# Output and down projection once per block in quarters of 256 features, and the first 16 weight casts two per input tile

## The chip, the cores and the metric

One Trainium2 chip. The same program runs on 8 cores, each with its own data: core c takes one half of the 16 blocks of prompt sequence c // 2 and four of the 32 sample sequences. No core waits for another. The metric is device time in microseconds, that of the slowest core.

## The reference

One layer of a hybrid block, cut to what matters here. The attention and the recurrent part give each position 1024 mixed features (512 and 512), `w_out` brings them back, and a gated feed forward with a short convolution follows:

```python
x = x + jnp.concatenate([o_mla, o_rg], axis=-1) @ w_out          # (.., 1024) @ (1024, 1024)
up = rmsnorm(x, norm_ffn_g) @ w_ffn_up                             # (.., 5632)
upc, new_ff_buf = causal_dwconv(up, ff_buf, w_ffn_conv, b_ffn_conv)
x = x + (jax.nn.gelu(upc[..., :FF_DIM]) * upc[..., FF_DIM:]) @ w_ffn_down   # FF_DIM = 2816
y = rmsnorm(x, final_norm_g)
```

Prompts are 4 x 8192 positions, samples 32 x 16 with a cache of 2048 positions.

## The kernel before, in words

**Blocks and threads.** A block is 512 positions, four tiles of 128. A core goes over 16 blocks for keys and values (threads X, K, R: normalise, `W_IN` at L975, the recurrent part L1473 to L1498) and owns every second of them, k = 0 to 7. For an owned block there are queries (Q), attention (S for the scores L1558, L1559 and the exponentials L1569, V for L1625, L1626, O for the division, L1580 to L1608) and F, the part that the change rewrites. The attention of block k grows with k. The sample sequences have threads of their own (D at the start, E at the end).

**The order.** Every thread is a Python generator per engine. Each `yield` gives a priority, about the block number; F of block k has k + 1.02 to k + 1.99, so that it runs beside the attention of block k + 1. `plan` (L212) runs all generators on a stand-in with costs for instructions and DMA (`RATE`, L209), takes at each moment the ready piece of lowest priority, and writes down one fixed order per engine. The program is then issued in that order with semaphores. An engine, and SP's and POOL's queues too, work strictly in this order: what stands behind a waiting instruction waits as well. The last owned block, k = 7, has no attention after it; only E runs beside its F.

**F, block k.** All weights were cast from f32 to bf16 in DRAM at the start by software DMA from POOL's queue (`W_gp`, L586): four casts of 256 KB at each input tile t from 2 on, output projection first, then up, then down; a cast may be issued only when the one 16 before it has landed. F's tiles of 256 KB come from there through a ring of five buffers `WF` (`F_sp`, L1650), in the order in which `F_mm` uses them.

- Output projection (`F_mm`, L1797), in two halves `pr` of two tiles and two halves `n` of 512 features: 8 accumulations of 8 matmuls of 512 columns, one PSUM bank each. Each half `pr` reads all 8 weight tiles. `F_vec` L1747 adds the bank to the residual in `XM[0]` or `XM[1]`, which SP loaded from `xp` (L1663); `Fs_sp` L1688 stores the sum to `xm_s`; ScalarE squares it into the one buffer `XNF` (L1710), POOL makes the factor (L1728, L1731), VectorE scales (L1752), TensorE transposes (L1809), VectorE copies to `XN2T` (L1759). The second half loads its `XM` when the first half's is stored and scaled.
- Up projection (L1819), 22 pairs: ScalarE and VectorE do the convolution (L1863, L1879, L1884) and the gelu (L1894, L1915, L1900), POOL one product (L1907), and VectorE writes the gate product to `HT` (L1924).
- Down projection (L1838), again in halves `pr` and `n`, with 11 weight tiles each: 176 matmuls of 512 columns. `XM` is loaded back from `xm_s` (L1674), for the second half once y of the first is stored; L1770 adds, L1718 squares, L1775 scales, L1694 stores y.

The sample pass E does the same for 80 rows, with tiles `WR` (L2281, L2299, L2311). A feed forward convolution needs the two positions ahead of a block: they run through E as `HX2` (L1735), so E's up projection begins after the last block's output projection.

## Time and profile before

| what | before |
|---|---|
| three timed runs, median (lowest to highest) | 3225.49 us (3222.85 to 3564.43) |
| the profiled execution | 3208.65 us |
| its span on the slowest core (3187.6 to 3207.6 on the eight) | 3207.6 us |
| TensorE busy, of the span | 2663.3 us (83%) |
| ScalarE, VectorE, POOL busy | 2166.7, 1965.8, 713.8 us |
| DMA | 586.48 MB |

Times are microseconds. PE is TensorE's matmul, PEld its weight load, DVE VectorE, ACT ScalarE, POOL GpSimd, SP the queue that issues most DMAs. Matmuls are pipelined: a row's duration holds the latency, and the distance of two starts is the price. A wait is put down to what came last ahead of it.

### The profile page before, as it was taken

What the parts mean: (1) busy time and instruction counts of PE and PEld (TensorE: products, weight loads), DVE (VectorE), ACT (ScalarE), POOL (GpSimd) and SP (SyncE); (2) the same over time, 40 slices, a digit from 0 to 9 for tenths busy, and PEclk for the clock granted to TensorE, in tenths of its full rate; (3) what the DMA queues carried; (4) which work ended last, traced back from release to release, by engine and by line L of the source; (5) the groups of instructions that cost most, each with busy time, mean ns of one, the idle gap of its engine ahead of it and who ended that gap; (6) DMA issues with size and microseconds to landing.
All of it is one profiled execution on the core that took longest, in us unless ns stands there. A gap on an engine that the chain in (4) does not pass through costs nothing.

```text
span 3207.6 us, 54166 instructions; the slowest of 8 cores (3187.6 to 3207.6 us)
## 1 busy us (share of the span) xinstructions
PE 2663.3 (83%) x13539; PEld 1247.2 (39%) x13804; DVE 1965.8 (61%) x3203; ACT 2166.7 (68%) x3204; POOL 713.8 (22%) x1366
## 2 busy tenths in 40 slices
PE   3354668888898899989998999999997899995665
PEld 1222333444344444444444444444443344442332
DVE  3455569967876696568756665556653355513992
ACT  2354467757776877688867897699975788862441
POOL 5303232312221231122213111111201022100331
PEclk7777789999999999999998999999999999997898
DMA  9977775577567856786677556785557866675456
GB/s 167 154 126 129 144 174 151 159 230 216 169 191 212 246 147 188 215 229 183 181 225 213 165 151 189 215 247 157 167 154 187 235 149 155 184 203 183 146 167 209
DMA packets 379242, 586.48 MB, mean 183 GB/s; under 512 B 118288, under 2 KB 143696, under 8 KB 378240
## 3 DMA queue, kind: packets, MB, share of 16 engines
q1 hardware_dynamic: 361232, 554.06, 60.3%
q0 software_dynamic: 17712, 28.94, 7.4%
q8 instruction: 127, 2.08, 0.3%
q14 instruction: 171, 1.40, 0.1%
HBM read 546.69 MB, written 86.59 MB: 197 GB/s over the span
## 4 chain that ended last, share of the span: by engine, by line
PE 60%; DMA 10%; ACT 9%; issue 9%; DVE 7%; POOL 3%; SPq 1%; DVEq 0%; ACTq 0%; POOLq 0%; another core or an unknown queue 0%
PE PSA L1819 14%; PE PSA L1838 8%; PE PSA L1625 6%; PE PSA L1626 6%; PE PSA L1558 6%; PE PSA L1559 6%; ACT PT L1569 4%; PE PSA L1797 3%; DMA XT<-xp 3%; PE PSA L1473 3%; DMA kn_s<-KP 2%; DMA WF<-wdn_s 1%; DMA WF<-wout_s 1%; PE PSA L975 1%; PE PSA L1498 1%
## 5 line engine op out<-in xcount | busy, mean ns | idle before, releaser
L1569 ACT ACTIVATE PT<-PSA 128x1024 bf16<-128x1024 f32 (+2 forms) x1152 | 1106.6, 989 | 407.1 <-PE PSA L1559 386.7
L1819 PE MATMUL PSA<-XN2T,WF 128*128 128x512 bf16 x2751 | 671.3, 386 | 50.5 <-ACT RA L2131 25.2
L1625 PE MATMUL PSA<-PT,VS 128*128 128x512 bf16 (+1 forms) x1096 | 413.8, 379 | 98.1 <-ACT PT L1569 87.9
L1558 PE MATMUL PSA<-QT,KX 128*128 128x512 bf16 (+1 forms) x1117 | 421.8, 379 | 33.6 <-ACT PT L1569 28.1
L1626 PE MATMUL PSA<-PT,VS 128*128 128x512 bf16 (+2 forms) x1138 | 422.9, 372 | 10.6 <-ACT PT L1569 6.4
L1559 PE MATMUL PSA<-QT,KX 128*128 128x512 bf16 (+2 forms) x1135 | 422.6, 373 | 8.6 <-DVE XNT L641 5.8
L1819 PEld LDWEIGHTS PSA<-XN2T,WF 128*128 128x128 bf16 x2816 | 274.0, 99 | 385.2 <-issue 84.4
L1907 POOL TENSOR_TENSOR ACB<-ACB,ACA 128x512 f32<-128x512 f32 x176 | 244.9, 1391 | 721.8 <-DVE ACB L1884 721.6
L1838 PE MATMUL PSA<-WF,HT 128*128 128x512 bf16 x1376 | 343.5, 384 | 40.5 <-DMA WF<-wdn_s 35.0
L1625 PEld LDWEIGHTS PSA<-PT,VS 128*128 128x128 bf16 x1152 | 113.0, 98 | 299.4 <-issue 210.5
L1838 PEld LDWEIGHTS PSA<-WF,HT 128*128 128x128 bf16 x1408 | 136.6, 99 | 204.9 <-issue 56.4
L1558 PEld LDWEIGHTS PSA<-QT,KX 128*128 128x128 bf16 x1152 | 113.4, 98 | 186.4 <-issue 69.4
L1879 DVE SCALAR_TENSOR_TENSOR ACA<-PSA,CST,ACA 128x511 f32<-128x511 f32 x176 | 131.1, 745 | 78.2 <-ACT ACA L1863 75.9
L1473 PE MATMUL PSA<-XNT,WR 128*128 128x512 bf16 x498 | 133.9, 406 | 44.6 <-DMA WR<-wrgx_s 25.0
L1863 ACT ACTIVATE ACA<-PSA,CST 128x512 f32<-128x512 f32 x176 | 136.9, 778 | 47.6 <-PE PSA L1819 36.0
L1879 DVE SCALAR_TENSOR_TENSOR ACB<-PSA,CST,ACB 128x511 f32<-128x511 f32 x176 | 130.7, 743 | 62.6 <-ACT ACB L1863 60.3
L1863 ACT ACTIVATE ACB<-PSA,CST 128x512 f32<-128x512 f32 x176 | 136.5, 776 | 39.4 <-PE PSA L1819 34.0
L1559 PEld LDWEIGHTS PSA<-QT,KX 128*128 128x128 bf16 x1152 | 113.5, 99 | 121.2 <-issue 6.0
L1383 DVE SCALAR_TENSOR_TENSOR XC<-RX,CST,XC 128x512 f32<-128x512 f32 (+1 forms) x204 | 150.6, 738 | 11.6 <-DVE XC L1383 0.9
L1626 PEld LDWEIGHTS PSA<-PT,VS 128*128 128x128 bf16 x1152 | 113.2, 98 | 91.2 <-issue 3.4
L1924 DVE SCALAR_TENSOR_TENSOR HT<-GF,ACB 128x512 bf16<-128x512 f32 x176 | 120.9, 687 | 41.5 <-POOL ACB L1907 24.5
L1915 DVE SCALAR_TENSOR_TENSOR GF<-GF,ACA 128x512 f32<-128x512 f32 x176 | 129.1, 734 | 23.8 <-ACT GF L1894 23.4
(289 smaller groups left out, 4097.9 us busy)
## 6 DMA issues: line engine op xcount, KB each, us to landing
WF<-wup_s SPq DMA_DIRECT2D x352, 256.0 KB, 2.8
WF<-wdn_s SPq DMA_DIRECT2D x352, 256.0 KB, 4.0
VS<-vs_s SPq DMA_DIRECT2D x288, 256.0 KB, 4.0
KX<-kn_s SPq DMA_DIRECT2D x288, 128.0 KB, 3.5
KX<-kr_s SPq DMA_DIRECT2D x288, 128.0 KB, 3.7
XT<-xp SPq DMA_DIRECT2D x64, 512.0 KB, 6.5
WF<-wout_s SPq DMA_DIRECT2D x128, 256.0 KB, 6.6
WR<-wrgx_s SPq DMA_DIRECT2D x68, 256.0 KB, 5.4
```

The costliest lines, as they stand in the source:

```text
L1383: q.e.scalar_tensor_tensor(out=x, in0=r_x(c, b)[:, :, j:j + L], scalar=w[:, j:j + 1], in1=x, op0=ALU.mult, op1=ALU.add).then_inc(*R_dve.ma ...
L1473: i = q.e.matmul(PS[p][:, 0:N], WR[w % 3][:, k, :], xs[:, k, :], start=k == 0, stop=k == 7)
L1558: q.e.matmul(PSP[p][:, 0:n0], KX[i % 3][:, tt * 128:(tt + 1) * 128], QT[:, h, l0:512], start=True, stop=True)
L1559: q.e.matmul(PSP[p][:, n0:n0 + n1], KX[i % 3][:, (tt + 1) * 128:(tt + 2) * 128], QT[:, h, l1:512], start=True, stop=True).then_inc(*A_qk.m ...
L1569: q.e.activation(out=PT[m % 3][:, 0:n0 + n1], in_=PSP[banks.of("s", k, h, u)][:, 0:n0 + n1], func=AF.Exp, scale=SCALE).then_inc(*A_act.mar ...
L1625: q.e.matmul(PS[a][:, l0:512], VS[i % 3][:, tt, :], PT[m % 3][:, 0:n0], start=u == 0, stop=False)
L1626: q.e.matmul(PS[a][:, l1:512], VS[i % 3][:, tt + 1, :], PT[m % 3][:, n0:n0 + n1], start=False, stop=u == 4 * k + 3).then_inc(*A_av.mark("v ...
L1819: i = q.e.matmul(PS[p], WF[w % 5][:, c * 128:(c + 1) * 128], XN2T[:, c, :], start=c == 0, stop=c == 7)
L1838: i = q.e.matmul(PS[p], HT[:, 2 * c + x, tk], WF[w % 5][:, x * 512:(x + 1) * 512], start=c == 0 and x == 0, stop=c == 10 and x == 1)
L1863: i = q.e.activation(out=(ACB if isb else ACA)[j % 2][:], in_=PS[p], func=AF.Identity, scale=CST[:, C_FCW + ch * 3 + 2:C_FCW + ch * 3 + 3] ...
L1879: q.e.scalar_tensor_tensor(out=ac[:, 1:512], in0=PS[p][:, 0:511], scalar=CST[:, C_FCW + ch * 3 + 1:C_FCW + ch * 3 + 2], in1=ac[:, 1:512], ...
L1907: q.e.tensor_tensor(out=ACB[j % 2][:], in0=ACB[j % 2][:], in1=ACA[j % 2][:], op=ALU.mult).then_inc(*G_pool.mark("ab", k, j))
```

## The change

The output projection and the down projection run over all four tiles of the block at once, in quarters `n` of 256 features. Two tiles share a PSUM bank (256 columns each). Each weight tile then serves the whole block and is fetched once; the down projection's last tile of each quarter is half as large. The residual of four tiles has to be held: tiles 0 and 1 in `XM` to the end, tiles 2 and 3 in the memory of `HT` (first 8 rows) during the output projection and in that of `XN2T` during the down projection, with waits for it in SP, VectorE's `H_vec` and `F_vec`. Tile 1 is no longer stored to `xm_s`, tile 0 only with the two rows that E reads. The normalised tile has three buffers (`XNF` and the two of `GF`). Casts: the first 16 come two per input tile, from tile 2; the others four per tile from tile 10. `E` uses the same quarters. In the diff, `F_mm`'s and `F_vec`'s removed lines are left out (they stand above); the edits of E and of keys of waits (`"o", 1, 1, 3` to `"o", 3, 1`) are left out.

```diff
-    XM = [sb("XM%d" % i, [128, D], F32) for i in range(2)]
+    XMM = sb("XMM", [128, 2, D], F32)
+    XM = [XMM[:, i, :] for i in range(2)]
...
-    CASTS = ([("o", n_, c_) for n_ in range(2) for c_ in range(4)] +
+    CASTS = ([("o", n_, c_) for n_ in range(4) for c_ in range(2)] +
              [("u", j_, s_) for j_ in range(NPAIR) for s_ in range(2)] +
-             [("d", n_, c_) for n_ in range(2) for c_ in range(11)])
+             [("d", n_, c_) for n_ in range(4) for c_ in range(6)])
 
     def w_tile(kind, a, c, out, up, down):
         if kind == "u":
             return up[a, c].rearrange("p k n -> p (k n)")
-        return (out if kind == "o" else down)[a, :, 2 * c:2 * c + 2, :].rearrange("p a n -> p (a n)")
+        return (out if kind == "o" else down)[a, :, 4 * c:min(4 * c + 4, 22), :].rearrange("p a n -> p (a n)")
+
+    def w_len(kind, c):
+        return 512 if (kind, c) == ("d", 5) else 1024
 
     def W_gp(q):
         for i, x in enumerate(CASTS):
-            t = 2 + i // 4
+            t = 2 + i // 2 if i < 16 else 10 + (i - 16) // 4
...
-                        q.wait_ge(*F_pe.at("wf", WFI[k - 1, "o", 1, 1, h // 4]))
+                        q.wait_ge(*F_pe.at("wf", WFI[k - 1, "o", 3, 0]))
...
+    XHH = HT[:].rearrange("p a s -> p (a s)")[:, 0:4096].bitcast(F32).rearrange("p (a n) -> p a n", a=2)
+    XYY = XN2T[:].rearrange("p a s -> p (a s)").bitcast(F32).rearrange("p (a n) -> p a n", a=2)
+    NF = [XNF[:], GF[0][:].bitcast(BF16), GF[1][:].bitcast(BF16)]
+
+    def x_res(s):
+        return XM[s] if s < 2 else XHH[:, s - 2, :]
+
+    def y_res(s):
+        return XM[s] if s < 2 else XYY[:, s - 2, :]
...
     def F_sp(q):
         for i, x in enumerate(WFL):
-            k, kind = x[0], x[1]
-            if kind == "o" and x[3] == 0 and x[4] == 0:
-                for s2 in range(2):
-                    t = 4 * (2 * k + 1) + 2 * x[2] + s2
-                    if x[2]:
-                        q.wait_ge(*W_xm.at(k, s2))
-                        q.wait_ge(*F_dve.at("xf", k, s2))
-                    elif k:
-                        q.wait_ge(*W_y.at(k - 1, 2 + s2))
+            k, kind, a, c = x
+            if (kind, a, c) == ("o", 0, 0):
+                for s in range(4):
+                    t = 4 * (2 * k + 1) + s
+                    if s < 2:
+                        if k:
+                            q.wait_ge(*W_y.at(k - 1, s))
+                        else:
+                            q.wait_ge(*D_dve.at("xn"))
                     else:
-                        q.wait_ge(*D_dve.at("xn"))
-                    q.e.dma_start(out=XM[s2][:], in_=xp[t * 128:(t + 1) * 128, :]).then_inc(*L_xm.mark(k, "o", x[2], s2))
+                        q.wait_ge(*(F_pe.at("wf", WFI[k - 1, "d", 3, 5]) if k else D_pe.at("uk", 3)))
+                    q.e.dma_start(out=x_res(s), in_=xp[t * 128:(t + 1) * 128, :]).then_inc(*L_xm.mark(k, "o", s))
                     yield f_pri(*x) - 0.02
...
     def Fs_sp(q):
         for k in range(NOWN):
-            for s in range(4):
-                q.wait_ge(*F_dve.at("xo", k, s // 2, 1, s % 2))
-                q.e.dma_start(out=xm_s[k * 512 + s * 128:k * 512 + (s + 1) * 128, :], in_=XM[s % 2][:]
+            for s in (0, 2, 3):
+                n = 128 if s else 2
+                q.wait_ge(*F_dve.at("xo", k, 3, s // 2))
+                q.e.dma_start(out=xm_s[k * 512 + s * 128:k * 512 + s * 128 + n, :], in_=x_res(s)[0:n, :]
                               ).then_inc(*W_xm.mark(k, s))
-                yield f_pri(k, "o", s // 2, 1, 3)
+                yield f_pri(k, "o", 3, 1)
             for s in range(4):
                 p0 = 2 if s == 0 else 0
                 q.wait_ge(*F_dve.at("y", k, s))
-                q.e.dma_start(out=y_d[k * 512 + s * 128 + p0:k * 512 + (s + 1) * 128, :], in_=XM[s % 2][p0:128, :]
+                q.e.dma_start(out=y_d[k * 512 + s * 128 + p0:k * 512 + (s + 1) * 128, :], in_=y_res(s)[p0:128, :]
                               ).then_inc(*W_y.mark(k, s))
-                yield f_pri(k, "d", s // 2, 1, 10)
+                yield f_pri(k, "d", 3, 5)
...
     def F_scalar(q):
         q.wait_ge(*D_pe.at("xtr"))
         for k in range(NOWN):
+            if k:
+                q.wait_ge(*G_dve.at("h", k - 1, NPAIR - 1))
+                q.wait_ge(*F_act.at("ysq", k - 1, 3))
             for s in range(4):
-                if s or k:
-                    q.wait_ge(*F_pe.at("ft", k - (s == 0), (s - 1) % 4))
-                if s == 0 and k:
-                    q.wait_ge(*F_act.at("ysq", k - 1, 3))
-                q.wait_ge(*F_dve.at("xo", k, s // 2, 1, s % 2))
-                q.e.activation(out=XNF[:], in_=XM[s % 2][:], func=AF.Square,
-                               accum_out=STF[:, s % 4:s % 4 + 1]).then_inc(*F_act.mark("sq", k, s))
-                yield f_pri(k, "o", s // 2, 1, 3)
+                if s == 3:
+                    q.wait_ge(*F_pe.at("ft", k, 0))
+                q.wait_ge(*F_dve.at("xo", k, 3, s // 2))
+                q.e.activation(out=NF[s % 3], in_=x_res(s), func=AF.Square,
+                               accum_out=STF[:, s:s + 1]).then_inc(*F_act.mark("sq", k, s))
+                yield f_pri(k, "o", 3, 1)
             q.wait_ge(*F_pe.at("ft", k, 3))
+            q.wait_ge(*G_dve.at("h", k, NPAIR - 1))
             for s in range(4):
-                if s:
-                    q.wait_ge(*F_act.at("ysq", k, s - 1))
-                q.wait_ge(*F_dve.at("yo", k, s // 2, 1, s % 2))
-                q.e.activation(out=XNF[:], in_=XM[s % 2][:], func=AF.Square,
-                               accum_out=STF[:, s % 4:s % 4 + 1]).then_inc(*F_act.mark("ysq", k, s))
-                yield f_pri(k, "d", s // 2, 1, 10)
+                if s == 3:
+                    q.wait_ge(*F_act.at("ysq", k, 0))
+                q.wait_ge(*F_dve.at("yo", k, 3, s // 2))
+                q.e.activation(out=NF[s % 3], in_=y_res(s), func=AF.Square,
+                               accum_out=STF[:, s:s + 1]).then_inc(*F_act.mark("ysq", k, s))
+                yield f_pri(k, "d", 3, 5)
...
     def F_vec(q):
...
+            for n in range(4):
+                ns = slice(n * 256, (n + 1) * 256)
+                for pr in range(2):
+                    x = (XHH if pr else XMM)[:, :, ns]
+                    q.wait_ge(*L_xm.at(k, "o", 2 * pr))
+                    q.wait_ge(*L_xm.at(k, "o", 2 * pr + 1))
+                    q.wait_ge(*(F_pe.at("wf", WFI[k, "o", n, 1]) if pr else F_pe.at("o0", k, n)))
+                    q.e.tensor_tensor(out=x, in0=PS[banks.of("o", k, n, pr)].rearrange("p (a n) -> p a n", a=2), in1=x,
+                                      op=ALU.add).then_inc(*F_dve.mark("xo", k, n, pr))
+                    yield f_pri(k, "o", n, 1)
+            for s in range(5):
+                if s < 4:
                     q.wait_ge(*F_pool.at("r", k, s))
-                    q.e.tensor_scalar(out=XNF[:], in0=XM[s % 2][:], scalar1=STF[:, s:s + 1], scalar2=None,
+                    q.e.tensor_scalar(out=NF[s % 3], in0=x_res(s), scalar1=STF[:, s:s + 1], scalar2=None,
                                       op0=ALU.mult).then_inc(*F_dve.mark("xf", k, s))
-                    yield f_pri(k, "o", pr, 1, 3)
-                    q.wait_ge(*F_pe.at("ft", k, s))
+                    yield f_pri(k, "o", 3, 1)
...
+                if s:
+                    u = s - 1
+                    q.wait_ge(*F_pe.at("ft", k, u))
                     if k:
-                        q.wait_ge(*F_pe.at("wf", WFI[k - 1, "u", 21, 1]))
+                        q.wait_ge(*W_y.at(k - 1, 2))
+                        q.wait_ge(*W_y.at(k - 1, 3))
...
+            for n in range(4):
+                ns = slice(n * 256, (n + 1) * 256)
+                for pr in range(2):
+                    y = (XYY if pr else XMM)[:, :, ns]
+                    if pr:
+                        q.wait_ge(*L_xm.at(k, "d", 2))
+                        q.wait_ge(*L_xm.at(k, "d", 3))
+                    elif n == 0:
+                        q.wait_ge(*W_xm.at(k, 0))
+                    q.wait_ge(*(F_pe.at("wf", WFI[k, "d", n, 5]) if pr else F_pe.at("d0", k, n)))
+                    q.e.tensor_tensor(out=y, in0=PS[banks.of("dn", k, n, pr)].rearrange("p (a n) -> p a n", a=2), in1=y,
+                                      op=ALU.add).then_inc(*F_dve.mark("yo", k, n, pr))
+                    yield f_pri(k, "d", n, 5)
+            for s in range(4):
+                q.wait_ge(*F_pool.at("yr", k, s))
+                q.e.scalar_tensor_tensor(out=y_res(s), in0=y_res(s), scalar=STF[:, s:s + 1], in1=GFIN[:],
+                                         op0=ALU.mult, op1=ALU.mult).then_inc(*F_dve.mark("y", k, s))
+                yield f_pri(k, "d", 3, 5)
...
     def F_mm(q):
...
+            for n in range(4):
+                for c in range(2):
+                    w = WFI[k, "o", n, c]
+                    q.wait_ge(*L_wf.at(w))
+                    for pr in range(2):
+                        if c == 0:
+                            p = banks.take(q, ("o", k, n, pr), o, [(F_dve, ("xo", k, n, pr))])
+                        else:
+                            p = banks.of("o", k, n, pr)
+                        for x in range(4):
+                            for s in (2 * pr, 2 * pr + 1):
+                                tk = slice(s * 128, (s + 1) * 128)
+                                lhs = CATR[k % 2][:, x, tk] if c else OT[:, x, tk]
+                                i = q.e.matmul(PS[p][:, s % 2 * 256:s % 2 * 256 + 256], lhs,
+                                               WF[w % 5][:, x * 256:(x + 1) * 256], start=(c, x, s % 2) == (0, 0, 0),
+                                               stop=(c, x) == (1, 3), skip_group_check=True)
+                        if pr:
+                            i.then_inc(*F_pe.mark("wf", w))
+                        elif c:
+                            i.then_inc(*F_pe.mark("o0", k, n))
+                        yield f_pri(k, "o", n, c)
+            for s in range(4):
+                q.wait_ge(*F_dve.at("xf", k, s))
+                p = banks.take(q, ("ft", k, s), o, [(F_dve, ("x2", k, s))])
+                for c in range(8):
+                    i = q.e.transpose(PSB[p][:, c * 128:(c + 1) * 128], NF[s % 3][:, c * 128:(c + 1) * 128], IDB[:, :])
+                i.then_inc(*F_pe.mark("ft", k, s))
+                yield f_pri(k, "o", 3, 1)
...
+            for n in range(4):
+                for c in range(6):
+                    w = WFI[k, "d", n, c]
+                    js = range(4 * c, min(4 * c + 4, NPAIR))
+                    q.wait_ge(*L_wf.at(w))
+                    q.wait_ge(*G_dve.at("h", k, js[-1]))
+                    for pr in range(2):
+                        if c == 0:
+                            p = banks.take(q, ("dn", k, n, pr), o, [(F_dve, ("yo", k, n, pr))])
+                        else:
+                            p = banks.of("dn", k, n, pr)
+                        for j in js:
+                            for s in (2 * pr, 2 * pr + 1):
+                                i = q.e.matmul(PS[p][:, s % 2 * 256:s % 2 * 256 + 256], HT[:, j, s * 128:(s + 1) * 128],
+                                               WF[w % 5][:, j % 4 * 256:j % 4 * 256 + 256], start=(j, s % 2) == (0, 0),
+                                               stop=j == NPAIR - 1, skip_group_check=True)
+                        if pr:
+                            i.then_inc(*F_pe.mark("wf", w))
+                        elif c == 5:
+                            i.then_inc(*F_pe.mark("d0", k, n))
+                        yield f_pri(k, "d", n, c)
...
-            q.wait_ge(*(F_pe.at("wf", WFI[k - 1, "d", 1, 1, 10]) if k else D_pe.at("uk", 3)))
+            q.wait_ge(*(F_pe.at("wf", WFI[k - 1, "d", 3, 5]) if k else D_pe.at("uk", 3)))
+            if j < 8:
+                q.wait_ge(*W_xm.at(k, 2 + j // 4))
+                q.wait_ge(*F_dve.at("xf", k, 2 + j // 4))
...
-    def halves(a, k):
-        return np.ascontiguousarray(a.reshape(k, 128, 2, 512).transpose(2, 1, 0, 3))
+    def quarters(a, k):
+        return np.ascontiguousarray(a.reshape(k, 128, 4, 256).transpose(2, 1, 0, 3))
...
```

## Rows read from the trace of the kernel before

**Rows 1.** Page, part 2: busy tenths in 40 slices of the span.
```profile
PE   3354668888898899989998999999997899995665
...
DMA  9977775577567856786677556785557866675456
```
**Rows 2.** Busy time by stretch, core 2 (count of instructions in brackets); clock, DMA share, GB/s.
```profile
0.00:160.00 160.00, 57.50 (x364) 32.13 (x368) 61.37 (x107) 46.68 (x92) 71.43 (x168) 0.77 0.95 160
160.00:240.00 80.00, 41.60 (x176) 16.16 (x179) 40.74 (x68) 40.81 (x59) 6.67 (x16) 0.75 0.72 127
320.00:640.00 320.00, 242.61 (x1166) 111.81 (x1188) 246.72 (x380) 199.25 (x311) 100.57 (x183) 0.89 0.66 157
1840.00:2080.00 240.00, 232.50 (x1125) 107.98 (x1147) 136.08 (x203) 190.54 (x252) 37.80 (x58) 1.00 0.64 188
3000.00:3100.00 100.00, 64.60 (x401) 31.35 (x408) 94.44 (x253) 45.78 (x152) 33.00 (x77) 0.90 0.41 127
```
**Rows 3.** Waits of TensorE: whole span (two rows), then from 2904 us on.
```profile
PE PSA L1625 <- ACT PT L1569: 87.9, 111, 4.4
...
PE PSA L1838 <- DMA WF<-wdn_s: 35.0, 9, 20.2
...
PE PSA L1838 <- DMA WF<-wdn_s: 22.1, 4, 20.2
PE PSA L1797 <- DMA WF<-wout_s: 18.2, 6, 7.3
```
**Rows 4.** Page, parts 2, 3 and 6: bytes, the software queue, down tiles.
```profile
DMA packets 379242, 586.48 MB, mean 183 GB/s; under 512 B 118288, under 2 KB 143696, under 8 KB 378240
...
q0 software_dynamic: 17712, 28.94, 7.4%
...
WF<-wdn_s SPq DMA_DIRECT2D x352, 256.0 KB, 4.0
```
**Rows 5.** Prices of matmuls: timeline at 2562 us, chain, weight loads by line.
```profile
2562.77 0.61 PE L1083 MATMUL PSA<-CKVB,PTH 128*128 128x257 bf16 x4
2563.22 0.61 PE L1809 MATMUL PSA<-IDB,XNF 128*128 128x128 bf16 x8
2563.66 0.38 PE L1625 MATMUL PSA<-PT,VS 128*128 128x512 bf16 x1
...
884.38 3.45 PE PSA L1819 x16
...
L1838 PEld LDWEIGHTS PSA<-WF,HT 128*128 128x128 bf16 x1408 | 136.6, 99 | 204.9 <-issue 56.4
```
**Rows 6.** Timeline of the last block's output projection: start, duration, instruction.
```profile
2911.12 1.01 PE L1797 MATMUL PSA<-WF,OT 128*128 128x512 bf16 x2 [6.68 <-DMA WF<-wout_s]
...
2938.07 1.48 PE L1797 MATMUL PSA<-WF,OT 128*128 128x512 bf16 x3 [7.31 <-DMA WF<-wout_s]
...
2952.13 0.74 DVE L1752 TENSOR_SCALAR XNF<-XM,STS 128x1024 bf16<-128x1024 f32 x1
...
2953.74 1.23 DVE L1759 TENSOR_TENSOR XN2T<-PSA,CST 128x1024 bf16<-128x1024 bf16 x1 [0.86 <-PE PSA L1809]
...
2960.68 1.57 PE L1819 MATMUL PSA<-XN2T,WF 128*128 128x512 bf16 x5 [0.22 <-issue]
```
**Rows 7.** Timeline of the last block's down projection and the end.
```profile
3139.38 4.48 PE L1838 MATMUL PSA<-WF,HT 128*128 128x512 bf16 x20 [1.46 <-DVE HT L1924]
...
3164.04 0.35 SPq L1674 DMA_DIRECT2D XM<-xm_s  x1
...
3174.32 11.73 PE L1838 MATMUL PSA<-WF,HT 128*128 128x512 bf16 x39 [20.20 <-DMA WF<-wdn_s]
...
3197.59 1.29 DVE L1770 TENSOR_TENSOR XM<-PSA,XM 128x512 f32<-128x512 f32 x2 [8.44 <-PE PSA L1838]
3198.37 1.06 ACT L1718 ACTIVATE XNF<-XM 128x1024 bf16<-128x1024 f32 x1 [40.56 <-DVE XM L1770]
```
**Rows 8.** Timeline of the first blocks: the first casts, and a wait behind them.
```profile
45.47 2.04 POOL L592 DMA_DIRECT2D wout_s<-w_out  x4
...
89.45 0.58 ACT L741 CAST KP<-PSA 128x512 bf16<-128x512 f32 x1 [11.14 <-DMA kn_s<-KP]
```

207 lines of the change are left out of this document (64 added, 143 removed).

## The prediction

> **What bounds the kernel now.** The cores end within 0.7% of each other, so no core is held by another and one core's stages are enough. I read the page's 40 slices first [rows 1]. The reader is to see three parts: in the first fifth TensorE is half idle and the DMA engines are at their fullest; in the long middle TensorE stands at 8 to 9 tenths; in the last eighth it falls again. The busy time by stretch gives sizes [rows 2]: of the first 160 us TensorE works 57 while the DMA engines are as good as full; from 320 to 640 it works 243 of 320; from 1840 to 2080 it works 232.5 of 240. From 3000 to 3100 VectorE is the full one, 94.4 of 100.
>
> The waits of TensorE say what ends its idle time [rows 3]. The largest, 87.9 us, is for the exponentials of the attention, which the change leaves alone. Weights of the down projection cost 35.0 us over the whole span, one wait of them 20.2. From 2904 on, the last block after its attention, down weights cost 22.1 and output weights 18.2. So only 12.9 us of waits for down weights lie before: there the attention fills TensorE while weights come in. What fetching weights once can bring must be sought in the last block, and what the casts can bring in the first 250 us; the average DMA share is no measure of either.
>
> **Part 1: fewer weight tiles, narrower matmuls.** Per block the output projection fetches 8 tiles of 256 KB, not 16, and the down projection 24 (four of them half), not 44: over 8 blocks 224 fewer, where down alone has 352 now [rows 4]. In bytes that is 224 x 0.262 + 32 x 0.131 = 62.9 MB less, and per block two stores and two loads of 512 KB go, 16.8 MB: about 507 of 586.5 MB remain.
>
> The same columns go through TensorE in twice as many matmuls: 8 x (64 + 176) = 1920 of 512 columns become 3840 of 256. No long run of 256 columns stands in the trace, so I bound it. Sixteen matmuls of 512 take 3.45 us, 0.2156 each; four of 257 columns take 0.45 until the next starts, 0.1125 each; eight transposes of 128 columns 0.44, 0.055 each [rows 5]. Each has a weight load of its own. At 2.4 GHz 512 columns are 0.2133 and 128 are 0.0533, so about 2 ns per matmul are left over, and two halves pay that once more. I take 2.3 ns: 1920 x 2.3 = 4.4, say +4.5 us. Twice the 257 column row is 0.225, 9.4 ns more than one of 512: 18 us is the upper end, 2 the lower.
>
> A weight load takes 99 ns by itself [rows 5]. The Trainium skill (TensorE: Matmul & The Clock Gate, The mechanism) speaks against the change here: it says that a weight load overlaps running matmuls only where the two address different row groups. By that rule every added load would be paid in full. The 257 column matmuls stand 112.5 ns apart with a full load each, so the trace does not agree.
>
> Evictions keep their number and their 512 elements (two tiles of 256 side by side): nothing. The sample pass gets 60 more matmuls and 4 more adds, under 5 us, mostly beside the attention or VectorE's up work: nothing, at most 2.
>
> **Part 2: the last block's output projection.** Now [rows 6] its first matmul starts at 2911.12, at about half pace; input tiles and weights of the second half are issued only when the first half is stored and normalised, and TensorE stands 7.31 us for them; the first up matmul comes at 2960.68. So 49.6 us pass, though 64 matmuls take 13.8. After the change four input loads of 512 KB stand in SP's queue ahead of the first weight tile, not two: 1 MB more at the mean rate of 183 GB/s [rows 4] is 5.7 us, so the start is near 2917. From there 8 tiles in one stream (2 MB, 11 us) feed 128 matmuls (14 us, and 4 for the slow start): 2935. Then four tiles are normalised in a row. As now, some 3 us pass to the first transposes and 1 to their end; VectorE then takes 0.74 + 1.23 and a gap, 2.1 us, per tile [rows 6]: 2935 + 4 + 8.4 = 2947 or 2948. That is 12 us earlier, -12. Bounds: -20, if the first loads are not in the way, and +5, if they and the stores of the block before hold the weights up longer. The three buffers for the normalised tile, where there was one, are in this number; elsewhere the attention covers what they save.
>
> **Part 3: the last block's down projection.** Until the last gate product the up projection is bound by VectorE [rows 2], to which the change adds nothing. Then [rows 7]: at 3139.38 down matmul 40 of 176 starts. SP's queue waits for y's first two stores before it reloads XM (the first at 3164.04), the weight tiles stand behind that, and TensorE waits 20.20 us. After the wait 39 matmuls take 11.73 us, 0.30 each and not 0.2156, at a lower clock: 3.3 us more. The last ends at about 3197.4. Without this, 137 matmuls and 14 of the sample pass take 151 x 0.2156 = 32.6 and end at 3172. After the change the residuals of tiles 2 and 3 are loaded ahead of the first down tile and nothing is reloaded midway: 272 + 28 matmuls of 0.110 are 33.0, also 3172. That is 25 us less; but 19 weight tiles and the sample's last in 33 us ask for 180 GB/s, about the mean rate, so I leave 3 us to late tiles: -22. Bounds: -28 and 0 (the weights set the pace alone).
>
> The end: the last adds start at 3197.59 and the span ends 10.0 us later; two tiles were left to square, scale and store. After the change four are left. Two more squares, 1.06 [rows 7] and the read of the sum, 1.25 each, stand in line on ScalarE: +2.5, at most +5, at least 0.
>
> **Part 4: the casts.** Software DMA moved 28.94 MB in 7.4% of the span [rows 4]: 237 / 28.94 = 8.2 us per MB with all 16 engines, 2.15 per cast of 0.262 MB. Now 16 are issued at tiles 2 to 5, the first at 45.47 [rows 8], and 16 at tiles 6 to 9; after the change 8 and 8, so 17.2 us less DMA work in each of these stretches. ScalarE waits 11.14 us for a store of kn_s behind the first lot [rows 8]. Up to 160 us the DMA share is 0.95, so the first 17.2 count nearly whole: I take 14. From 160 to 240 it is 0.72 [rows 2]: half, 8. The casts taken away come later, at tiles 18 to 24: 28 where 10 were, 18 x 2.15 = 39 us more DMA work. Between 320 and 640 TensorE is busy to 3 quarters and the DMA share is 0.66, so there is room; I give back a tenth, 4. Sum -18. Bounds: -34 (all of both lots) and +10 (a quarter of the 39 is paid, nothing won).
>
> **Part 5: the seams in the middle.** Removed: at most 12.9 us of waits for down weights and a few for output weights; most of it, -8. Added: tiles 2 and 3 of the residual lie over HT and XN2T, so SP loads them only after the last down or up matmul, and the next weight tiles stand behind them, the attention's KX and VS too; HT's first 8 rows wait for two stores, which land long before the first gate product; OT's last part is waited for two matmuls earlier. Two loads (1 MB, 5.7 us) and a landing of 4.0 [rows 4] leave the block 9.7 us without weights, which the attention's own matmuls fill: I take 1 us per block, +8. Bounds of both: -13 and +40 (rival 3 takes more). Sum 0.
>
> **Sum.** -12 - 22 + 2.5 - 18 + 4.5 + 0 = -45. The profiled execution took 3208.65 us around a span of 3207.6; its sum is 3163.65. The timed runs have their median at 3225.49 and their lowest at 3222.85; with the profiled one these three have a mean of 3219.0. From that the forecast is 3219 - 45 = 3174 us, 1.6% under the median shown.
>
> **The rivals.** (1) Both ends give their upper bounds: -20 - 28 + 2.5 - 34 + 4.5 = -75, so 3144. For it: DMA fills the first 160 us. Against it: other waits stand in that chain too. (2) The casts are not on the path, or are paid back when they come later: without their 18 it is 3192. For it: from 320 to 640, just where they go, TensorE is idle for 77 us already. (3) Slower: the seams. In each block SP's queue stands for 9.7 us behind the last up matmul, and for the 1 MB more ahead of the output weights another 5.7: 15.4 a block, 123 in all at most. It turns the sign from 45 / 8 = 5.6 us per block on; at 10 per block it is 3174 + 80 = 3254. For it: the reload stopped TensorE for 20.20 us where nothing filled it. Against it: before 2904 such waits came to 12.9 us in seven blocks. (4) Weight loads are not hidden: 1920 x 0.099 = 190 us more, 3364; against it the rows of 257 and 128 columns. (5) The change does less than it says, since the planner writes a new order for all engines: a few us to either side, part of the forecast's case.
>
> **How the numbers follow.** Chances: the forecast's case 0.56, (1) 0.20, (2) 0.12, (3) 0.11, (4) 0.01. The range is 3130 to 3235: it leaves out what lies beyond (1) and the upper half of (3), with the spread between runs about 2 in 10. A measurement of this kernel tells about 2% from no change, 3161 to 3290. Faster by over 2%: (1) and a tenth of the forecast's case, 0.25. Slower by over 2%: a third of (3) and (4), 0.05. Within: 0.70.
>
> **What would show it.** Right: 507 MB moved; matmuls of 256 columns 0.109 to 0.113 us apart; no wait of over 5 us for wdn_s; in the last block some 31 us from its first output matmul to its first up matmul, and 12 to 13 from the last adds to the end; the store of kn_s behind the first casts shorter by half. Wrong: the last block's down matmuls end more than 40 us after its last gate product; TensorE under 225 of 240 us in the middle; new waits for XM or weights of over 5 us in every block; the first 320 us of the old course not shorter by 10.

## The result

The changed kernel takes 3124.28 us as the median of its runs (lowest 3107.56), the kernel before on the same chip 3225.74 (lowest 3222.85). The ratio is 0.965 with a 95% interval of 0.9625 to 0.9675: 3.5% faster, about 113 us, where the forecast was 45 us and "within 2%" had 0.70 of the chances. The result lies below the predicted range. (The ratio leaves out executions that a lower TensorE clock on one group of cores had disturbed, for both kernels.) The profiled execution took 3107.56 us, 101.1 less than the one before.

From the page of the changed kernel, the lines that answer to rows 1 and 4: span, busy times, the slices of TensorE and the DMA engines, bytes, the software queue, the down matmuls and the down tiles.

```profile
span 3106.5 us, 57238 instructions; the slowest of 8 cores (3077.7 to 3106.5 us)
...
PE 2652.8 (85%) x15504; PEld 1447.4 (47%) x15784; DVE 1978.0 (64%) x3207; ACT 2162.0 (70%) x3204; POOL 718.3 (23%) x1368
...
PE   3464777999899999999999999999999799997667
...
DMA  9758787567456665675557565575555866565545
...
DMA packets 342997, 507.04 MB, mean 163 GB/s; under 512 B 114272, under 2 KB 144800, under 8 KB 341984
...
q0 software_dynamic: 18000, 28.94, 7.5%
...
L1857 PE MATMUL PSA<-WF,HT 128*128 128x256 bf16 x2816 | 351.3, 274 | 9.4 <-DMA WF<-wdn_s 7.8
...
WF<-wdn_s SPq DMA_DIRECT2D x160, 256.0 KB, 3.5
```

The reader is to see that the first row of slices has changed where it was not expected to: of the eights among the nines from the eighth slice on [rows 1], all but one have become nines. The volume fell by 79.4 MB as worked out, and the casts moved the same 28.94 MB.

Busy time by stretch, core 6, in the columns of rows 2. The last of them is the up projection of the last block, 100 us earlier than in rows 2 since everything has moved.

```profile
0.00:160.00 160.00, 61.64 (x363) 32.96 (x368) 62.02 (x108) 46.87 (x92) 64.49 (x159) 0.78 0.88 159
160.00:240.00 80.00, 47.82 (x207) 21.15 (x211) 49.06 (x80) 44.71 (x67) 10.78 (x23) 0.77 0.57 117
320.00:640.00 320.00, 259.24 (x1438) 135.84 (x1463) 261.88 (x407) 208.97 (x326) 112.49 (x201) 0.93 0.71 160
...
2900.00:3000.00 100.00, 64.31 (x388) 30.70 (x393) 93.31 (x258) 45.24 (x153) 31.95 (x77) 0.87 0.42 129
```

The up stage is as it was, full on VectorE (93.31 against 94.44 [rows 2]). The first 240 us hold 10.4 us more TensorE work, and 320 to 640 holds 16.6 more.

### Where the 105 us are

To see more than the slowest core I took the matmul starts out of the traces of all eight cores, and give medians over the cores. A marks the last attention matmul of a block; "lost" is the length of a stretch less its matmuls at columns / 2.4 GHz + 2.3 ns each, so a narrower matmul doesn't count as lost time. The traces of two cores lack 2% of their matmuls (the slowest core's is one of them, before and after); all cores issue the same order, so I took the matmuls of a stretch from the six whole traces. Medians of parts don't add up exactly (3 us here).

```
stretch                                        lost before  lost after  change
start to A of block 1                             328.9       295.5     -33.4
A of block 1 to A of block 7 ("the middle")       209.8       173.3     -36.5
A of block 7 to the last block's first up matmul   39.8        22.6     -17.2
from there to its first down matmul                70.2        74.9      +4.7
its down projection, to the end                    41.2        16.5     -24.7
all matmuls at that price                        2508.4      2513.0      +4.6
end of the program                               3201.6      3096.0    -105.5
```

Each of these stretches is from one execution. Over its eight cores the middle's lost time goes from 206 to 217 us before and from 170 to 175 after.

The tail came as the forecast had it, and a little better. What it didn't have is the middle, where part 5 put zero, and some 16 us at the start that are not the casts'.

The tail in the trace: the timeline of the last block's output projection after, answering to rows 6, then of its last down matmuls and the end, answering to rows 7 (start, duration, instruction, wait).

```profile
2837.62 0.22 PE L1630 MATMUL PSA<-PT,VS 128*128 128x128 bf16 x1
2847.23 3.57 PE L1816 MATMUL PSA<-WF,OT 128*128 128x256 bf16 x16 [9.38 <-DMA WF<-wout_s]
2850.59 2.23 PE L1816 MATMUL PSA<-WF,CATR 128*128 128x256 bf16 x16
2852.66 1.91 PE L1816 MATMUL PSA<-WF,OT 128*128 128x256 bf16 x16
2854.41 1.91 PE L1816 MATMUL PSA<-WF,CATR 128*128 128x256 bf16 x16
...
2866.55 0.61 PE L1828 MATMUL PSA<-IDB,XNF 128*128 128x128 bf16 x8 [3.25 <-DVE XNF L1764]
...
2877.39 1.48 PE L1838 MATMUL PSA<-XN2T,WF 128*128 128x512 bf16 x3 [1.32 <-DMA WR<-wup_s]
```
```profile
3045.08 2.29 PE L1857 MATMUL PSA<-WF,HT 128*128 128x256 bf16 x10 [1.05 <-DVE GF L1936]
...
3078.66 9.55 PE L1857 MATMUL PSA<-WF,HT 128*128 128x256 bf16 x86
...
3087.83 5.84 PE L1857 MATMUL PSA<-WF,HT 128*128 128x256 bf16 x52
3093.34 0.69 DVE L1789 TENSOR_TENSOR XMM<-PSA,XMM 128x512 f32<-128x512 f32 x1 [8.32 <-PE PSA L1857]
```

One stream of output matmuls, 30.2 us from the first to the first up matmul (49.6 before), and the 7.31 us are gone; and one stream of down matmuls without the 20.20 us. From the last adds' start (3093.34) to the end of the span are 13.2 us.

### The profile page after: what moved, and what is told of

It is laid out like the page before. It is cut to its first block, busy times and chain, and to the rows that moved or that the text cites. A ratio compares the mean times of both kernels' runs of the same rounds, so it can differ in the third digit from the quotient of the medians.

```text
span 3106.5 us, 57238 instructions; the slowest of 8 cores (3077.7 to 3106.5 us)
## 1 busy us (share of the span) xinstructions
PE 2652.8 (85%) x15504; PEld 1447.4 (47%) x15784; DVE 1978.0 (64%) x3207; ACT 2162.0 (70%) x3204; POOL 718.3 (23%) x1368
## 2 busy tenths in 40 slices
DMA packets 342997, 507.04 MB, mean 163 GB/s; under 512 B 114272, under 2 KB 144800, under 8 KB 341984
## 3 DMA queue, kind: packets, MB, share of 16 engines
q0 software_dynamic: 18000, 28.94, 7.5%
## 4 chain that ended last, share of the span: by engine, by line
PE 63%; ACT 10%; issue 9%; DMA 8%; DVE 6%; POOL 2%; SPq 1%; DVEq 0%; ACTq 0%; POOLq 0%; another core or an unknown queue 0%
PE PSA L1838 14%; PE PSA L1857 9%; PE PSA L1630 7%; PE PSA L1629 6%; PE PSA L1563 6%; PE PSA L1562 6%; ACT PT L1573 4%; PE PSA L1477 3%; PE PSA L1816 3%; DMA XT<-xp 2%; DMA kn_s<-KP 1%; PE PSA L979 1%; PE PSA L1502 1%; PE PSA L1197 1%; PE PSA L1179 1%
## 5 line engine op out<-in xcount | busy, mean ns | idle before, releaser
L1838 PE MATMUL PSA<-XN2T,WF 128*128 128x512 bf16 x2753 | 684.4, 387 | 39.2 <-ACT RA L2155 21.3
L1629 PE MATMUL PSA<-PT,VS 128*128 128x512 bf16 (+1 forms) x1054 | 396.0, 377 | 77.9 <-ACT PT L1573 56.5
L1838 PEld LDWEIGHTS PSA<-XN2T,WF 128*128 128x128 bf16 x2816 | 274.6, 99 | 370.9 <-issue 77.2
L1562 PE MATMUL PSA<-QT,KX 128*128 128x512 bf16 (+1 forms) x1090 | 410.6, 377 | 37.9 <-ACT PT L1573 35.8
L1857 PE MATMUL PSA<-WF,HT 128*128 128x256 bf16 x2816 | 351.3, 274 | 9.4 <-DMA WF<-wdn_s 7.8
L1857 PEld LDWEIGHTS PSA<-WF,HT 128*128 128x128 bf16 x2816 | 274.8, 98 | 85.8 <-issue 12.9
L1900 DVE SCALAR_TENSOR_TENSOR ACB<-PSA,CST,ACB 128x511 f32<-128x511 f32 x176 | 130.6, 742 | 49.6 <-ACT ACB L1884 47.8
```

What stands on the lines that cost most here:

```text
L1562: q.e.matmul(PSP[p][:, 0:n0], KX[i % 3][:, tt * 128:(tt + 1) * 128], QT[:, h, l0:512], start=True, stop=True)
L1629: q.e.matmul(PS[a][:, l0:512], VS[i % 3][:, tt, :], PT[m % 3][:, 0:n0], start=u == 0, stop=False)
L1838: i = q.e.matmul(PS[p], WF[w % 5][:, c * 128:(c + 1) * 128], XN2T[:, c, :], start=c == 0, stop=c == 7)
L1857: i = q.e.matmul(PS[p][:, s % 2 * 256:s % 2 * 256 + 256], HT[:, j, s * 128:(s + 1) * 128], WF[w % 5][:, j % 4 * 256:j % 4 * 256 + 256], st ...
L1900: q.e.scalar_tensor_tensor(out=ac[:, 1:512], in0=PS[p][:, 0:511], scalar=CST[:, C_FCW + ch * 3 + 1:C_FCW + ch * 3 + 2], in1=ac[:, 1:512], ...
```

## The experiments

T is the theory I came to after the result, and each expectation says how it stood when the kernel ran. Its first form was that fetching weights once in the middle is worth 36 us, although TensorE had hardly waited for weights there; the rival was the planner's new order by itself.

### The two halves of the change

e1_casts_only, the kernel before with the new order of casts:

```diff
-            t = 2 + i // 4
+            t = 2 + i // 2 if i < 16 else 10 + (i - 16) // 4
```

> The kernel before with the first 16 casts two per input tile; nothing else. The attention of block 1 ended 17 us earlier with the whole change (694 to 677 us) and its first product 26 us earlier (381 to 354). If the casts make the start shorter (forecast: 18 us), this run ends 15 to 25 us under before, about 3200, with the middle (end of attention 1 to end of attention 7, 2202 us before) unchanged. If the start was shortened by the fewer output weights of block 0 instead, it stays within 6 us of before.

Ratio 0.9913 (0.9885 to 0.9941). The end moves by -17.8 us, A of block 1 by -17.2, and the length of the middle by nothing (2199.3 us against 2199.0). So the casts are worth 18 us in this execution, all at the start; over all runs that the ratio counts, the median core is 25.5 us faster (3184.2 us against 3209.7).

e2_proj_only, the changed kernel with the old order of casts (the diff the other way round):

> The kernel after with the casts as before (four per tile from tile 2). If gains add up, it lies 15 to 25 us above after (about 3130), and the middle stays at 2151 us. If the casts are worth nothing, it equals after (3112).

Ratio 0.9697 (0.9661 to 0.9734). The end moves by -84.2, the middle loses 173.4 us against 209.8: the whole gain of the middle is the projections'. Lost time up to A of block 1 falls by 9.3 even so: the output and down projection of block 0 lie in it.

### Traffic, order, or both

e3_plan_double: the changed kernel, but the planner that writes the order of all engines is told that each output and down tile is twice as long. The transfers themselves stay.

```diff
+            d = q.e.dma_start(out=WF[i % 5][:, 0:w_len(kind, c)], ...)
+            if kind != "u" and isinstance(d, Timed):
+                d.size *= 2
+                d.occ *= 2
```

> The kernel after, but the planner is told that each output and down weight tile is twice as large and twice as long to issue; the DMAs on the chip are those of after (507 MB). Theory O (order: the planner spread these matmuls thin because it counted twice the bytes, and the attention then ran nearly alone and waited for its exponentials): the middle goes back up by 25 to 50 us from 2151, total 3135 to 3160. Theory T (traffic: the real bytes slowed the attention's own loads): middle stays at 2151, total 3112 within 10. Theory C (chance of the planner): either, unrelated to where the projections are.

Its profiled execution took 3134.64 us, 27 over the changed kernel's; the middle loses 185.7 (+12). Not a byte differs: the order alone costs this.

e5_traffic: the changed kernel with each output and down tile copied once more from memory to memory (five scratch buffers), which the planner isn't told. e6_plan_and_traffic: both edits.

```diff
+            if kind != "u":
+                if m >= 5:
+                    q.wait_ge(*L_jk.at(m - 5))
+                d = q.e.dma_start(out=junk_s[m % 5, :, 0:w_len(kind, c)], in_=w_tile(...))
+                if isinstance(d, Timed):
+                    d.size = d.occ = 0
+                d.then_inc(*L_jk.mark(m))
```

> The kernel after in exactly its order, with one more DMA beside each output and down weight tile: the tile is copied to a scratch in DRAM that nobody reads, and the planner is told that it costs nothing. So the DMA engines carry about as much as before (some 565 MB loaded or copied) in the order of after. Theory T (traffic): the lost time of TensorE in the middle goes from 173 us back towards 209. Theory O (order): it stays within 8 us of 173. The last block's down projection may lose up to 10 us in both.

> The kernel of e3_plan_double in exactly its order (output and down weight tiles counted double by the planner), with the same extra copies on the chip as e5_traffic. If order and traffic add up, its lost time in the middle is that of e3_plan_double (186 us) plus what e5_traffic adds to 173. If the order written for heavy traffic absorbs the traffic, it stays at 186.

e5: ratio 0.995 (0.9927 to 0.9973), 570.01 MB, the middle loses 237.7, 64 more than after, with a wide spread over the cores (213 to 257). e6: 0.9895 (0.9839 to 0.9951), 208.5 (197 to 215). The same copies cost some 64 us of the middle under an order that knows nothing of them, and 23 (208.5 - 185.7) under one with room for them. That an order can be written around transfers is shown; how dear a weight fetch is isn't, since these are copies between two places in memory, each takes some 0.5 us of SP's queue, which also waits for the copy five before it, and they hold up the attention's own loads. TensorE's waits in e5 from 700 to 2830 us (line waited for: us in total, times, longest):

```profile
PE PSA L1631 <- ACT PT L1575: 53.5, 75, 5.8
PE PSA L1564 <- DMA KX<-kr_s: 18.5, 5, 7.5
PE PSA L1829 <- DMA WF<-wout_s: 17.4, 12, 5.1
PE PSA L1870 <- DMA WF<-wdn_s: 14.3, 5, 7.9
PE PSA L1631 <- DMA VS<-vs_s: 14.0, 4, 6.3
```

e7_rate_260 asks how much is the planner's chance: it is told a rate of 260 for the queue, not 270.

```diff
-RATE = dict(sp=270e3, pool=150e3)
+RATE = dict(sp=260e3, pool=150e3)
```

> The kernel after with one number of the planner changed, the DMA rate it assumes for SP's queue, 260 and not 270 GB/s. Nothing is done differently but the order that comes out. Theory C (chance of the planner): the lost time in the middle moves by 10 us or more from 173, and so could the whole 36. Theories O and T: within 8 us.

Ratio 0.9658 (0.9603 to 0.9713), the middle loses 6 us less, the end is 6 later: this other order moves single microseconds, rival 5's size. It is one order only, and a difference of under some 10 us between two kernels of different order isn't safely put down to their edits.

### The ladder: quarters, resident residual, one fetch

e8_quarters_reload: the changed kernel's quarters, three norm buffers and casts, but two passes over the pairs of tiles, each with its own weight fetches and with the residual in the two buffers of XM, stored and loaded again as before. e4_two_passes: the same two passes with the residual resident, as in the changed kernel. e4 against e8 is thus the residual alone, and the changed kernel against e4 the one fetch.

```diff
 # e4 and e8: quarters, but two passes
-            for n in range(4):
-                for pr in range(2):
+            for pr in range(2):
+                for n in range(4):
...
 # e8 alone: the residual in two buffers
-        return XM[s] if s < 2 else XHH[:, s - 2, :]
+        return XM[s % 2]
...
-        return XM[s] if s < 2 else XYY[:, s - 2, :]
+        return XM[s % 2]
```

> The kernel after with each weight tile fetched twice per block again, once for tiles 0 and 1 and once for tiles 2 and 3; quarters, resident residual, buffers and casts as after. Theory O and theory T both expect the middle to go back up by 25 to 50 us (2175 to 2200). In the last block the 20 us stall for the reload must stay away (no reload), so from its last gate product to the end at most 10 us more than after (about 49 us there). Total about 3150 to 3170. If it equals after, weights were not the matter and the resident residual was.

> The kernel before in quarters: two passes over the weights as in e4_two_passes, three buffers for the normalised tile, casts as after, but the residual again in two buffers, stored to xm_s and loaded back for each half of the block. e4_two_passes lost 189 us in the middle, before 209. If the resident residual gave these 20 us, this run loses 205 to 212 and has the stall of some 20 us in the last down projection, total about 3185. If the quarters or the norm buffers gave them, it stays near 189.

e4: ratio 0.9735 (0.97 to 0.977), 570.02 MB. e8: 0.9992 (0.9944 to 1.004), 586.74 MB.

```
end of the program against before    middle, lost   last A to the end
casts alone (e1)              -17.8       208.9        307.3
+ quarters, norm buffers (e8) -18.3       218.7        305.2
+ resident residual (e4)      -66.1       189.0        280.6
+ one fetch per block (after) -105.5      173.3        267.8
```

The quarters alone give 0.5 us; in the middle they lose 9 to 10. Keeping the residual resident gives 48 us, 30 of them in the middle, and one fetch gives 39, 16 of them in the middle.

These are single executions, and e8's is the fastest of its runs, e4's the slowest of the three that count. Over all runs that the ratios count, the median core takes 3184.2 us in e1, 3194.8 in e8, 3132.2 in e4 and 3099.0 in the changed kernel. By these the quarters cost 11 us, the resident residual gives 63 and one fetch 33. The kernel before, run beside them each time, has its median core at 3202.8 to 3209.7, so each step is uncertain by some 7 us; the residual is the largest step either way.

My theory up to then had put the middle down to the weight fetches, and e4 was to lose 25 to 50 us there. It lost 16. The larger part was the residual, which I had priced only in the last block.

### Why no wait had shown it

In the kernel before, the first half of each down projection is followed by some 25 us without a down matmul (21.2 to 27.9 over the eight blocks), and that of each output projection by 15 to 25. That is where XM is normalised or stored and loaded again. In the changed kernel the gaps halfway through a projection are at most 3.7 us, in e4 at most 4.2. Busy time in one such seam of before, core 2, with the 22 and 27 us on its sides (columns as in rows 2: TensorE, its weight loads, VectorE, ScalarE, GpSimd, clock, DMA share, GB/s):

```profile
1606.00:1628.00 22.00, 21.89 (x106) 10.21 (x107) 6.69 (x12) 15.18 (x21) 1.07 (x4) 1.00 0.61 170
1628.00:1653.20 25.20, 21.87 (x123) 9.99 (x124) 21.50 (x33) 23.08 (x34) 4.30 (x11) 1.00 0.84 228
1653.20:1680.00 26.80, 25.85 (x141) 12.98 (x142) 11.95 (x21) 12.04 (x21) 7.00 (x18) 1.00 0.87 269
```

In the seam only attention and input work is left for TensorE, ScalarE is busy for 23.08 of 25.20 us with the exponentials and casts, and TensorE loses 3.3 us. Its waits there, all of them above 0.1 us:

```profile
PE PSA L1625 <- ACT PT L1569: 1.5, 2, 1.0
PE PSA L1193 <- DVE DEN L1598: 0.7, 1, 0.7
PE PSA L1193 <- DVE QT L1162: 0.5, 1, 0.5
PE PSA L1625 <- ACT VX L747: 0.2, 1, 0.2
```

None of them names XM, a weight or a DMA: TensorE's stream has no down matmul there, since the planner knew of the reload and wrote other work into the place. The price of the transfer shows as a wait for the attention. The twelve seams of this kind between 750 and 2870 us, summed, and the whole stretch 740 to 2880, before:

```profile
sum 280.70, PE 229.79 PEld 107.16 DVE 195.95 ACT 246.07 POOL 57.11; mean PE 19.15 PEld 8.93 DVE 16.33 ACT 20.51 POOL 4.76
```
```profile
740.00:2880.00 2140.00, 1989.36 (x10086) 932.23 (x10287) 1305.89 (x1994) 1686.88 (x2298) 419.29 (x733) 0.99 0.68 192
```

In the seams TensorE is idle for 50.9 of 280.7 us, 18%; outside them for 99.7 of 1859.3, 5.4%. At 5.4% the seams would have cost 15, so they cost 36 more. That is too much: this core's trace lacks 2% of the matmuls, and a missing one counts as idle. On the six cores with whole traces the seams are idle for 41 to 45 us (15 to 16%), the rest of the middle for 5%, and the seams cost 27 to 30 us more than their share. In e8, which has the seams too, the same sum is 53.5 of 263.4 (20%), and outside it 85.5 of 1876.6 (4.6%), 41 more than its share (32 to 42 on six cores). e4 has no gap halfway, and its middle loses 30 us less than e8's. Sum for e8's twelve seams, and its whole stretch:

```profile
sum 263.40, PE 209.87 PEld 100.85 DVE 181.88 ACT 232.14 POOL 50.45; mean PE 17.49 PEld 8.40 DVE 15.16 ACT 19.34 POOL 4.20
...
740.00:2880.00 2140.00, 2000.98 (x11693) 1072.11 (x11692) 1300.15 (x1984) 1663.52 (x2275) 412.51 (x726) 0.99 0.69 190
```

The same look finds what the second fetch costs. e4's output projections have gaps of 11.6 to 16.2 us elsewhere, in blocks 1 to 5 behind their 40th matmul, where the five buffers of `WF` are used up. All gaps of 3 us and more in the middle's output projections, the halfway ones left out, come to 133 to 135 us in e4, and TensorE is idle for 19 to 22 of them; in the changed kernel to 30 and 3.4; in e3, which differs from it only in the plan, to 67 to 70 and 15 to 17. So most of e3's 12 us and of the 16 that one fetch gives lie in such gaps too.

e10_before_plan_half tests the reading that the planner moves a transfer's price from one name to another: the kernel before, its planner told that output and down tiles take half as long. All transfers stay.

```diff
+            d = q.e.dma_start(out=WF[i % 5][:], in_=w_tile(*y, wout_s, wup_s, wdn_s))
+            if kind != "u" and isinstance(d, Timed):
+                d.size /= 2
+                d.occ /= 2
```

> The kernel before, but the planner counts output and down weight tiles half in size and issue time; the DMAs on the chip are those of before. If the order alone made the middle (theory O), it loses less than 209 us there, about 195. If the order must fit the real traffic and the reloads (what e5_traffic and e8_quarters_reload suggest), it loses as much as before or more, 209 to 240, since TensorE now stands behind weights that are not there.

Ratio 1.0056 (1.0024 to 1.0089); the middle loses 229.3, some 19 us more (209 to 237 over the cores). TensorE's waits from 700 to 2890 us on the slowest core of each, first before (L1838 is the down projection, L1797 the output projection), then e10 (L1842 and L1801):

```profile
PE PSA L1625 <- ACT PT L1569: 71.7, 99, 3.0
...
PE PSA L1838 <- DMA WF<-wdn_s: 10.9, 3, 5.5
...
PE PSA L1797 <- DMA WF<-wout_s: 2.1, 4, 1.1
```
```profile
PE PSA L1625 <- ACT PT L1569: 52.4, 71, 3.0
PE PSA L1842 <- DMA WF<-wdn_s: 37.4, 23, 10.7
PE PSA L1801 <- DMA WF<-wout_s: 18.0, 20, 2.6
```

With the same bytes, waits put down to weights rise from 13.0 to 55.4 us, those put down to the exponential fall by 19.3 (on the six whole traces from 9 to 19 us to 30 to 53, and from 73 to 80 down to 56 to 60). How much a transfer is waited for *by name* is thus a property of the order. The 12.9 us on which part 5 stood don't tell what the transfers cost.

e11_two_passes_plan_half does the same to e4, with real weight tiles where e5 had copies (the edit is e10's).

> The kernel e4_two_passes (weights fetched twice, residual resident; 189 us lost in the middle), its planner told half of size and issue time for output and down tiles. It is e5_traffic with loads into SBUF that are really used and not copies in DRAM. If traffic under an order that does not count it is dear, as e5_traffic had it (233), it loses 205 to 235. If that was the scratch copies' doing, it stays at 180 to 195.

The middle loses 186.8 us, where e4 loses 189.0. The 205 to 235 that I expected of a dense order over doubled fetches didn't come; it is the rival's 180 to 195. Real fetches twice over cost 14 to 16 us of the middle under either plan. e5's 64 are the price of its copies, not of the weight traffic. The lowest run of e11 is 3136.21 us, that of e4 3137.69: no difference.

### The casts, denser still

e9_casts_one: the changed kernel with one cast per tile for the first eight tiles, then five per tile.

```diff
-            t = 2 + i // 2 if i < 16 else 10 + (i - 16) // 4
+            t = 2 + i if i < 8 else 10 + (i - 8) // 5
```

> The kernel after with the casts dealt later still: the first 8 (output weights) one per input tile from tile 2, the rest five per tile from tile 10, so that the last comes at tile 23. In tiles 2 to 9 8 casts instead of 16. If the start is still held by software DMA, the attention of block 1 ends 5 to 12 us earlier than after (677 us) and so does everything. If what is left of the waits there has other causes, it equals after within 5 us.

Lowest run 3139.01 us, 31 over the changed kernel's lowest. The attention of block 0 ends at 294.0 us where it ended at 341.6, but that of block 1 begins at 384.5, not 354.3, and those 30 us stay: A of block 1 is 29 late, the end 23; the middle's lost time differs by 5 us. What came next was not ready. TensorE's waits in e9 from 290 to 395 us:

```profile
PE PSA L1188 <- DVE CQN L1150: 31.6, 2, 26.0
PE PSA L1197 <- ACT KP L745: 12.4, 1, 12.4
```

They are for the next block's own input (its normalised query side and its keys). In the changed kernel the first of these waits is 2.8 us in the same window. That this third spreading of the casts loses 20 to 30 us is what its lowest run and the starts on its cores show; whether the casts' DMA work or the new order made the input late I did not separate.

## Why the prediction was wrong, step by step

**What bounds it.** "There the attention fills TensorE while weights come in", and "what fetching weights once can bring must be sought in the last block": this is the failed sentence. It took the list of waits [rows 3] for a list of causes. In a program whose order is planned, a stall that the planner foresaw has been filled with something else and has lost its name. Attention and input work alone don't fill TensorE: ScalarE sets their pace (88% busy over the twelve seams), and the 87.9 us of waits for exponentials, "which the change leaves alone", were in part the price of what it removes (part 5 below).

**Part 1, fewer tiles, narrower matmuls: right.** 507.04 MB against about 507. The +4.6 us of the table are worked out with the same 2.3 ns and prove nothing. In the timeline above 16 matmuls of 256 columns with 16 weight loads start every 1.75 us, 0.109 each. Over a whole trace the down matmuls stand 0.1092 us apart after and 0.2158 before, so 1920 x (2 x 0.1092 - 0.2158) = +5 us, against +4.5. The page TensorE: Matmul & The Clock Gate of the Trainium skill (The mechanism) would have let a load overlap only where row groups differ; 3840 full loads beside full matmuls say no, and rival 4 is out. In the middle, though, the quarters in two passes lost 9 us (e8: 218.7 against before's 209.8), whose cause stays open.

**Part 2, the last output projection: -12 forecast, -17.2 measured.** The 31 us from first output to first up matmul are 30.2. What was mis-sized is the start: +5.7 for two more input loads ahead of the weights, but the distance from the last attention matmul is 9.4 us against 8.6 before. That these loads lay beside the attention is my reading; no run separates it.

**Part 3, the last down projection: right.** -22 + 2.5 forecast; from the first up matmul to the end it is 249.3 us before and 229.5 after, -19.8 (the first down matmul comes 5 us later, the rest is 25 shorter). The end's 13.2 us were forecast at 12 to 13. The ladder shows by what: against e8, e4 with the reload gone gains 24.6 of the tail's 38, output projection included; one fetch gives 12.8.

**Part 4, the casts: the sum right (-17.8 in one execution, -25.5 over the runs, against -18 with bounds of -34 and +10), one sign wrong.** The store of kn_s was to be shorter by half. The wait for it is 9.67 us after and 11.14 before [rows 8]:

```profile
92.14 0.59 ACT L745 CAST KP<-PSA 128x512 bf16<-128x512 f32 x1 [9.67 <-DMA kn_s<-KP]
```

The gain lies behind 160 us: until then TensorE does 4 us more work, in the next 80 us 6 more, and the DMA share of that stretch falls from 0.72 to 0.57.

**Part 5, the seams: 0 forecast, -36.5 measured, and some 9 to 16 more for block 0.** This is the term that failed. Its lower bound, -13, was all the waits by name; its upper bound and rival 3 priced the 9.7 us per block in which no weights come. The reload that part 3 priced at 20 us a time in the last block stands in every block twice. I left it out of the middle altogether because nothing waited for it there. By the ladder the middle's change is made up of 30 us less for the resident residual, 16 less for the one fetch and 10 more for the quarters. Waits after, from 700 to 2830 us:

```profile
PE PSA L1629 <- ACT PT L1573: 46.7, 73, 3.8
...
PE PSA L1857 <- DMA WF<-wdn_s: 7.8, 2, 6.3
...
PE PSA L1816 <- DMA WF<-wout_s: 4.9, 1, 4.9
```

The line that held 71.7 us of waits for the exponential holds 46.7 (73 to 80 and 54 to 57 on whole traces), and three waits for weights are left in six blocks, so rival 3's mechanism costs next to nothing. One of the three, 6.3 us, breaks the sign "no wait of over 5 us for wdn_s". Waits by the name of weights come to 9 to 19 us before and 9 to 17 after on the whole traces: by name the middle won nothing.

**Rivals.** Rival 1 (3144) had the right side for the wrong reason: the last output projection gave 17.2 of its 20 us, the last down projection with the end 20 of 25.5, but the casts 18 to 25 of 34; the rest came out of the middle and block 0. Rival 2 is out by e1, 3 and 4 by the above; 5 is single microseconds by e7's one other order. The rival missing was "the middle gains as well", and the chances could not hold what no case described.

**Open:** which part of the 16 us by which one fetch shortens the middle is bytes and which is room in the order: e3 and e11 give the two prices (12 and 14), and each reaches the whole, so they replace each other rather than add. Open too is what made block 1's input late in e9, and how the residual's 48 to 63 us divide between its 16.7 MB of stores and loads and the hole in the order.

## What to carry to other kernels

Where an order is written by a planner or by hand, don't price a transfer by the waits that bear its name. Look for the stretches in which its consumer is missing from the stream, and compare the bounding engine's idle share inside and outside of them: here 15 to 18% against 5%. When a stall at the end of the program is found, ask in how many earlier places the same code runs, and what had to be written over it there. And split a change by adding its parts one at a time: quarters alone were worth nothing, the residual that they made room for 48 to 63 us, one fetch 33 to 39.

## What the runs showed of the hardware

A weight load of 128 by 128 ran entirely beside matmuls of 256 columns: 0.109 us from one to the next, where the load's own duration is 98 ns ([rows 5] had only 257 columns). And after the 9.38 us in which TensorE stood still, the first 16 matmuls took 3.36 us (2847.23 to 2850.59), 0.21 each, nearly twice the later 0.109. The granted clock was 0.50 from 2847.2 to 2850.6 us, the lower of its two levels (1.2 GHz), 0.84 over the next 2 us and 1.00 (2.4 GHz) from 2852.6 to 2863.
